# Taking the products of constants out of TensorE's stream at four entries of a two-block transformer kernel

## The chip, the cores and the metric

One Trainium2 chip, one core of it. The metric is device time in microseconds (us) of one execution; lower is better. The kernel before takes 3098.3 us (median of three runs, 3098.27 to 3100.63).

## What is computed

Two transformer blocks, one behind the other, on 1024 tokens of 1024 features in float32. The first has a mixer (windowed pooling and sparse attention with a top-256 selection), a cross-attention to 256 memory rows and a gated feed-forward part of width 2816. The second has two kinds of attention (4 latent heads, 4 differential heads) and a feed-forward part of width 4096. Cut to its frame:

```python
h = _rmsnorm(x, norm_mix_pre)
x = x + _rmsnorm(_mixer_sublayer(h, w_in, ...), norm_mix_post)
h = _rmsnorm(x, norm_mem_pre)
x = x + _rmsnorm(_memory_cross_attention(h, mem, ...), norm_mem_post)
h = _rmsnorm(x, norm_ffn_pre)
x = x + _rmsnorm(_swiglu(h, w_gate_up, w_down), norm_ffn_post)
...
x = x + jnp.concatenate([o_mla, o_diff], axis=-1) @ w_out[layer]
h = _rmsnorm_2(x, mlp_norm_w[layer])
x = x + jnp.square(jax.nn.relu(h @ w_up[layer])) @ w_down[layer]
```

## The kernel before, in words

The order of every engine's work is written out by hand, with counting semaphores between the engines; nothing schedules it. Activations lie transposed in SBUF, as 8 tiles of 128 features by 1024 tokens. A weight matrix comes in slabs of 128 by 1024, two at a time. Each operand of a large product is split into a high part that TensorE takes as it is and a low part with the rest; `product` (L1157 to L1159) then issues three passes of 128 rows by 512 tokens: high by high, low by high, high by low. `tile` (L1164) accumulates one output tile over its 8 feature tiles, 48 passes. `over_features` (L1207) sums over the partitions by a product with `ones`; the norms are built on it.

At several places a stage begins with the first two slabs side by side: for each feature tile k, TensorE waits for the low part of that tile from DVE, then issues 12 passes (two slabs, two halves of the tokens, three passes). Four of these places are the subject here. In the order of the program:

1. The first entry (L1228 to L1250): TensorE waits for the constants, issues 41 products of `ones` by `ones` into a PSUM bank that nobody reads, waits for the first two slabs, and then for the low part of the input's first tile (`x_raw_lo`, L2885 on DVE). At k = 7 stands the product that sums the squares of the input (`acc` by `ones`, L1207).
2. The entry to the memory queries (`first_tiles`, called at L1490): behind the totals of the squares (L1207) come 22 products of `ident` by `ones` (`kept_busy`, L1178), then the slabs' wait, then the wait for `normed_lo` (L2866 on DVE).
3. The entry to the first feed-forward part (`first_tiles`, called at L1610): behind the total of `acc` (L1207) come 40 such products, then the wait for `ffn_in_lo` (L3115 on DVE).
4. The entry to the second block's output projection (L1855): behind the last product of the attention (L1827) TensorE waits for the last attention result on DVE (`o_stage`, L3530), issues 16 such products, then waits for `o_all_lo` (L3567 on DVE).

A product of float32 operands runs as two passes in the trace, so the 119 products are 238 passes of 128 rows by 128 columns. They signal no semaphore, and what they write is overwritten. TensorE works in order: what stands behind them waits until they are through.

Of the kernel before, what the change touches and what calls it, by code (L numbers as in the profile page):

```python
# [24 lines left out]
P = 128  # L25
# [96 lines left out]
def program(nc, t):  # L122

    out = t["out"]
    with ExitStack() as ctx:
# [16 lines left out]
        def small(name, shape, dt=F32):  # L142
            size = int(np.prod(shape[1:])) * (2 if dt == BF16 else 4)
            here = place[0]
            place[0] += -(-size // 32) * 32
            return at(name, here, shape, dt)
# [10 lines left out]
        ident = small("ident", [P, P])  # L157
        ident16 = small("ident16", [P, P], BF16)
        tri = small("tri", [P, P])
        ones = small("ones", [P, P])  # L160
# [14 lines left out]
        def pair(name, offset, shape):  # L175

            size = int(np.prod(shape[1:])) * 4
            return at(name + "_hi", offset, shape, F32R), at(name + "_lo", offset + size, shape, F32R)
# [58 lines left out]
        ffn_in = pair("ffn_in", AR, [P, KT, S])  # L237
# [68 lines left out]
        ps = ctx.enter_context(nc.psum_tensor("ps", [P, 8, HALF], F32))  # L306

        def wide(slot):

            return ps[:, 2 * slot:2 * slot + 2, :].rearrange("p b n -> p (b n)")  # L310
# [842 lines left out]
        def _(pe):  # L1153
            def product(out, stationary, moving, start, stop):

                (sh, sl), (mh, ml) = stationary, moving
                nc.tensor.matmul(out, sh, mh, start=start, stop=False)  # L1157
                nc.tensor.matmul(out, sh, ml, start=False, stop=False)  # L1158
                return nc.tensor.matmul(out, sl, mh, start=False, stop=stop)  # L1159

            def weight(s, b, width=P):
                return w_hi[s][:, b:b + width], w_lo[s][:, b:b + width]

            def tile(s, first, src, kt, slot, between=None, late=(None,)):  # L1164


                out = wide(slot)
                for k in range(kt):
                    if k == late[0]:
                        pe.wait_ge(*late[1:])  # L1170
                    for n in range(0, S, HALF):
                        last = product(out[:, n:n + HALF], weight(s, first + k * P),
                                       (src[0][:, k, n:n + HALF], src[1][:, k, n:n + HALF]), k == 0, k == kt - 1)
                    if between and k == 1:
                        between()
                return last

            def kept_busy(products):  # L1178

                for _ in range(products):  # L1180
                    nc.tensor.matmul(ps[:, 2, 0:P], ident[:], ones[:], start=True, stop=True)

            def first_tiles(slabs, name, src, busy=22, totals=False):

                tiles, before = PRE[name]
                kept_busy(busy)
                for s in range(2):
                    pe.wait_ge(w_split, SLABS[slabs][0] + s + 1)
                for k in range(tiles):
                    if totals and k:  # L1190
                        total_tile(name, k - 1, 3)
                    if totals and k == tiles - 1:
                        total_tile(name, k, 3)
                    pe.wait_ge(n_lo, before + k + 1)
                    for s in range(2):
                        for n in range(0, S, HALF):
                            last = product(wide(s)[:, n:n + HALF], weight(s, k * P),
                                           (src[0][:, k, n:n + HALF], src[1][:, k, n:n + HALF]), k == 0, k == tiles - 1)
                        if k == tiles - 1:
                            last.then_inc(w_used, 1)  # L1200
                        elif k == 3 and s == 0:
                            last.then_inc(front_used, 1)
# [12 lines left out]
            def total_tile(name, k, slot=2):  # L1215

                tiles, before = PRE[name]
                pe.wait_ge(n_sq, before + k + 1)
                over_features(wide(slot), tmp[k % 2], ones[:], k == 0, k == tiles - 1).then_inc(
                    n_sum if k == tiles - 1 else n_added, 1)  # L1220
# [5 lines left out]


            pe.wait_ge(dve_consts, 1)  # L1228
            for _ in range(41):
                nc.tensor.matmul(ps[:, 2, 0:P], ones[:], ones[:], start=True, stop=True)  # L1230
            for s in range(2):
                pe.wait_ge(w_split, s + 1)
            for k in range(KT):
# [17 lines left out]
            def half_by_half(n):  # L1251

                pe.wait_ge(front_split, FRONT_FIRST.index(n) + 1)
                return KT // 2, w_split, n + 1
# [84 lines left out]
            for n in range(4):  # L1339
                last = nc.tensor.matmul(ps[:, 4 + n, :], flip[:], bias[:, 2 * n:2 * n + 2, :].rearrange("p h u -> p (h u)"),  # L1340
                                        start=True, stop=True)
            last.then_inc(flipped, 1)
            pe.wait_ge(bias_done, 1)
            for n in range(3):
                last = nc.tensor.matmul(ps[:, 4 + n, :], flip[:],
                                        bias_2[:].rearrange("p h u -> p (h u)")[:, n * HALF:(n + 1) * HALF],
                                        start=True, stop=True)
# [140 lines left out]
            pe.wait_ge(mkv_hi, 2)  # L1488
            pe.wait_ge(mkv_lo, 1)
            first_tiles("mem_query", "mem_pre", normed)  # L1490
            for n in range(2, MEM_HEADS):
                s = SLABS["mem_query"][0] + n
# [114 lines left out]
                    last.then_inc(w_used, 1)  # L1607

            pe.wait_ge(y_free, 2 + 2 * KT)
            first_tiles("ffn", "ffn_pre", ffn_in, 40, True)  # L1610
            tile(0, 0, ffn_in, KT, 2, late=half_by_half(s0 + 2)).then_inc(w_used, 1)
            pe.wait_ge(w_split, s0 + 4)
            pe.wait_ge(n_rs, 5)
# [240 lines left out]

            s0 = SLABS["out_2"][0]  # L1855
            pe.wait_ge(a_out, GROUPS)
            kept_busy(16)
            for s in range(2):
                pe.wait_ge(w_split, s0 + s + 1)
            for k in range(KT):  # L1860
# [2124 lines left out]
```

## Time and profile before

| | |
|---|---|
| time, median of three runs | 3098.3 us |
| time of the profiled execution | 3097.81 us |
| span of the profiled execution (first to last instruction) | 3096.0 us |
| outside the span | 1.8 us |
| TensorE (PE) busy | 2968.7 us (96%) |
| DVE / POOL / ACT busy | 2024.1 / 1614.1 / 1240.3 us |
| mean granted TensorE clock, of full speed | 0.987 |

The profile is of one execution. PE is TensorE's matmul stream, DVE VectorE, ACT ScalarE, POOL GpSimd. A line such as L1181 is that of the program below; a helper's line stands for every call of it. The granted clock is a share of full speed, 1.00 at 2.4 GHz and 0.50 at 1.2 GHz. A pass is pipelined: the next starts before its end, so the distance between starts (the pitch) is what a pass costs, and the duration is longer.

### The profile page before, as it was taken

What the parts mean: (1) busy time and instruction counts of PE and PEld (TensorE: products, weight loads), DVE (VectorE), ACT (ScalarE), POOL (GpSimd) and SP (SyncE); (2) the same over time, 40 slices, a digit from 0 to 9 for tenths busy, and PEclk for the clock granted to TensorE, in tenths of its full rate; (3) what the DMA queues carried; (4) which work ended last, traced back from release to release, by engine and by line L of the source; (5) the groups of instructions that cost most, each with busy time, mean ns of one, the idle gap of its engine ahead of it and who ended that gap; (6) DMA issues with size and microseconds to landing.
All of it is one profiled execution on the core that took longest, in us unless ns stands there. A gap on an engine that the chain in (4) does not pass through costs nothing. (4 is left out here: it accounts for less than half of the span.)

```text
span 3096.0 us, 39493 instructions
## 1 busy us (share of the span) xinstructions
PE 2968.7 (96%) x12980; PEld 2323.8 (75%) x12980; DVE 2024.1 (65%) x2971; ACT 1240.3 (40%) x1988; POOL 1614.1 (52%) x1019
## 2 busy tenths in 40 slices
PE   9999998999999999999899999999999999999997
PEld 7787785668877678888788677578666788877886
DVE  7899965646354677777648632455984766675648
ACT  4322215620234544444222432345775467662221
POOL 3254333324441378888678334463001477777877
PEclk9999999999999999999999999999999999999999
DMA  3122310025110244444885122633422267788774
GB/s 125 35 92 99 146 51 14 1 89 203 55 67 22 89 153 163 163 166 163 327 305 179 50 82 109 187 99 82 101 74 102 85 256 262 264 310 340 265 256 175
DMA packets 156607, 449.30 MB, mean 145 GB/s; under 512 B 17084, under 2 KB 28516, under 8 KB 155720
## 3 DMA queue, kind: packets, MB, share of 16 engines
q1 hardware_dynamic: 128656, 369.68, 34.1%
q10 hardware_dynamic: 27832, 78.08, 6.8%
q8 instruction: 69, 1.13, 0.1%
q14 instruction: 50, 0.41, 0.0%
HBM read 298.25 MB, written 148.13 MB: 144 GB/s over the span
## 5 line engine op out<-in xcount | busy, mean ns | idle before, releaser
L850 POOL TENSOR_TENSOR left_lo<-part_in,left_hi 128x512 fp32r<-128x512 f32 x414 | 576.0, 1405 | 252.3 <-ACT left_hi L2675 89.8
L739 POOL TENSOR_TENSOR w_hi<-w_raw,zero 128x1024 fp32r<-128x1024 f32 x70 | 134.1, 1916 | 492.5 <-PE ps L1159 487.6
L845 POOL TENSOR_TENSOR part_in<-part_in,part_in 128x512 f32<-128x512 f32 x252 | 359.1, 1425 | 35.1 <-DMA part_in<-mlp_weights_dram 14.5
L742 POOL TENSOR_TENSOR w_lo<-w_raw,w_hi 128x1024 fp32r<-128x1024 f32 x70 | 194.8, 2783 | 5.5
L1157 PE MATMUL ps<-h_hi,w_hi 128*128 128x512 f32 x480 | 188.4, 393 | 5.9 <-DVE h_lo L2866 5.9
L1159 PE MATMUL ps<-h_hi,w_lo 128*128 128x512 f32 x480 | 187.4, 390 | 0.0
L1158 PE MATMUL ps<-h_lo,w_hi 128*128 128x512 f32 x480 | 187.3, 390 | 0.0
L769 POOL TENSOR_TENSOR w_hi<-w_raw,zero 128x512 fp32r<-128x512 f32 x5 | 8.4, 1677 | 324.0 <-PE ps L1159 324.0
L1157 PE MATMUL ps<-down_t,left_hi 128*128 128x512 f32 x432 | 170.6, 395 | 6.7 <-POOL left_lo L850 3.2
L1158 PE MATMUL ps<-down_t,left_hi 128*128 128x512 f32 x432 | 169.6, 393 | 0.0
L1159 PE MATMUL ps<-down_t,left_lo 128*128 128x512 f32 x432 | 169.5, 392 | 0.0
L2959 DVE MATCH_REPLACE8 score<-top,score 128x1024 f32<-128x1024 f32 (+2 forms) x192 | 166.7, 876 | 0.0
L2955 DVE MAX8 top<-score 128x8 f32<-128x1024 f32 (+2 forms) x192 | 161.0, 880 | 0.0
L2695 ACT ACTIVATE left_hi<-part_in 128x512 fp32r<-128x512 f32 x96 | 59.2, 630 | 201.3 <-PE ps L1159 175.5
L2328 ACT ACTIVATE left_hi<-part_in 128x512 fp32r<-128x512 f32 x140 | 84.8, 626 | 117.8 <-PE ps L1159 44.7
L1157 PE MATMUL ps<-sums_hi,left_hi 128*128 128x512 f32 x320 | 125.8, 393 | 1.6 <-DVE block_first L3222 1.1
L1159 PE MATMUL ps<-sums_hi,left_lo 128*128 128x512 f32 x320 | 124.7, 390 | 0.0
L1158 PE MATMUL ps<-sums_lo,left_hi 128*128 128x512 f32 x320 | 124.6, 389 | 0.0
L1157 PE MATMUL ps<-normed_hi,w_hi 128*128 128x512 f32 x272 | 116.4, 428 | 6.5 <-DVE normed_lo L3366 4.3
L830 POOL TENSOR_TENSOR mix_rows<-mix_rows,stat 128x128 f32<-128x128 f32 (+7 forms) x48 | 55.0, 1146 | 113.3 <-DVE stat L3000 113.0
L1157 PEld LDWEIGHTS ps<-h_hi,w_hi 128*128 128x128 f32 x480 | 90.4, 188 | 26.9 <-DVE h_lo L2866 8.1
L1159 PE MATMUL ps<-normed_hi,w_lo 128*128 128x512 f32 x272 | 106.8, 393 | 0.0
(605 smaller groups left out, 8743.6 us busy)
## 6 DMA issues: line engine op xcount, KB each, us to landing
w_raw<-weights_dram SPq DMA_DIRECT2D x102, 512.0 KB, 3.2
part_in<-ffn_weights_dram SPq DMA_DIRECT2D x144, 256.0 KB, 3.3
part_in<-mlp_weights_dram SPq DMA_DIRECT2D x144, 256.0 KB, 4.6
mlp_parts_scratch<-part_t SPq DMA_DIRECT2D x64, 512.0 KB, 4.6
down_t<-mlp_parts_scratch SPq DMA_DIRECT2D x64, 512.0 KB, 6.3
ffn_parts_scratch<-part_t SPq DMA_DIRECT2D x44, 512.0 KB, 4.6
down_t<-ffn_parts_scratch SPq DMA_DIRECT2D x44, 512.0 KB, 6.3
mlp_parts_scratch<-part_b SPq DMA_DIRECT2D x32, 512.0 KB, 4.9
```

What stands on the lines that cost most here:

```text
L739: nc.gpsimd.tensor_tensor(w_hi[s][:], raw[s][:], zero[:, 0:1].broadcast_to([P, 1024]), ALU.add).then_inc(w_rounded, 1)
L742: nc.gpsimd.tensor_tensor(w_lo[s][:], raw[s][:], w_hi[s][:].bitcast(F32), ALU.subtract).then_inc(w_split, 1)
L830: nc.gpsimd.tensor_tensor(row, row, mix_stat(unit, 5).broadcast_to([P, n]), ALU.mult).then_inc(probs_ready, 1)
L845: tt(part_in[p][dst][:], part_in[p][dst][:], part_in[p][other][:], ALU.add).then_inc(left_summed, 1)
L850: tt(lo[:], src[:], hi[:].bitcast(F32), ALU.subtract).then_inc(w_split, 1)
L1157: nc.tensor.matmul(out, sh, mh, start=start, stop=False)
L1158: nc.tensor.matmul(out, sh, ml, start=False, stop=False)
L1159: return nc.tensor.matmul(out, sl, mh, start=False, stop=stop)
L2328: nc.scalar.activation(left[i % 4][0][:], part_in[p][RAW_OF_UP[i]][:], ACT.Copy).then_inc(w_rounded, 1)
L2695: nc.scalar.activation(left[j % 4][0][:], src[:], ACT.Copy).then_inc(w_rounded, 1)
L2955: nc.vector.max(top8[:, e, :], sc).then_inc(dve_step, 1)
L2959: nc.vector.match_replace(sc, top8[:, e, :], sc, TAKEN).then_inc(dve_step, 1)
```

## The change

It deletes the products of constants and the helper that issues them, at all four places, with the argument that gave their number. Every wait stays.

```diff
-            def kept_busy(products):
-
-                for _ in range(products):
-                    nc.tensor.matmul(ps[:, 2, 0:P], ident[:], ones[:], start=True, stop=True)
-
-            def first_tiles(slabs, name, src, busy=22, totals=False):
+            def first_tiles(slabs, name, src, totals=False):
 
                 tiles, before = PRE[name]
-                kept_busy(busy)
                 for s in range(2):
                     pe.wait_ge(w_split, SLABS[slabs][0] + s + 1)
...
             pe.wait_ge(dve_consts, 1)
-            for _ in range(41):
-                nc.tensor.matmul(ps[:, 2, 0:P], ones[:], ones[:], start=True, stop=True)
             for s in range(2):
                 pe.wait_ge(w_split, s + 1)
...
-            first_tiles("ffn", "ffn_pre", ffn_in, 40, True)
+            first_tiles("ffn", "ffn_pre", ffn_in, True)
...
             pe.wait_ge(a_out, GROUPS)
-            kept_busy(16)
             for s in range(2):
                 pe.wait_ge(w_split, s0 + s + 1)
```

TensorE at place 3, before (the number behind a name is a buffer's, the brackets are the semaphores waited for; `norm_lo` is the one that `ffn_in_lo` raises):

```order
L1207 MATMUL ps<-acc,ones 128x512 [waits norm_post_added]
L1207 MATMUL ps<-acc,ones 128x512
L1181 MATMUL ps<-ones,ident 128x128 [waits y_free]
L1181 MATMUL ps<-ones,ident 128x128 x39
L1157 MATMUL ps<-ffn_in_hi,w_hi_51 128x512 [waits norm_lo,w_split]
L1158 MATMUL ps<-ffn_in_lo,w_hi_51 128x512
L1159 MATMUL ps<-ffn_in_hi,w_lo_53 128x512
```

And the same place with the change:

```order
L1201 MATMUL ps<-acc,ones 128x512 [waits norm_post_added]
L1201 MATMUL ps<-acc,ones 128x512
L1157 MATMUL ps<-ffn_in_hi,w_hi_51 128x512 [waits w_split,norm_lo,y_free]
L1158 MATMUL ps<-ffn_in_lo,w_hi_51 128x512
L1159 MATMUL ps<-ffn_in_hi,w_lo_53 128x512
```

The first product of the stage now stands directly behind the total and takes over the wait that the deleted products had. Nothing else has changed its place. At place 4 it is the same, before:

```order
L1827 MATMUL ps<-diagonal,ones 128x512 [waits attn_diagonal]
L1181 MATMUL ps<-ones,ident 128x128 [waits attn_out]
L1181 MATMUL ps<-ones,ident 128x128 x15
L1157 MATMUL ps<-o_all_hi,w_hi_51 128x512 [waits heads_lo,w_split]
L1158 MATMUL ps<-o_all_lo,w_hi_51 128x512
```

With the change (`heads_lo` is raised by `o_all_lo`, `attn_out` by `o_stage`):

```order
L1819 MATMUL ps<-diagonal,ones 128x512 [waits attn_diagonal]
L1157 MATMUL ps<-o_all_hi,w_hi_51 128x512 [waits w_split,heads_lo,attn_out]
L1158 MATMUL ps<-o_all_lo,w_hi_51 128x512
```

The wait for the attention's last result has moved to the first product of the projection, which waits for `o_all_lo` as before.

## Rows read from the trace of the kernel before

**Rows 1.** One line's instructions, L1181: count, shortest, median and longest duration in ns.

```profile
L1181 PE MATMUL ps<-ones,ident x156: 273/275/422, 881.2 to 2347.2; 128*128 128x128 f32 x156
```

**Rows 2.** The same view of L1230, 1.1 to 5.9 us.

```profile
L1230 PE MATMUL ps<-ones x22: 392/421/580, 1.1 to 5.7; 128*128 128x128 f32 x22
```

**Rows 3.** Timeline at place 1: start, duration, engine, line [idle before, released by].

```profile
1.10 11.73 PE L1230 MATMUL ps<-ones 128*128 128x128 f32 x82 [1.10 <-DVE ones L2878]
...
11.60 2.48 DVE L2885 SCALAR_TENSOR_TENSOR x_raw_lo<-x_in,cols,x_raw_hi 128x1024 fp32r<-128x1024 f32 x2
...
13.03 0.47 PE L1157 MATMUL ps<-x_raw_hi,w_hi 128*128 128x512 f32 x1 [0.20 <-DVE x_raw_lo L2885]
...
35.90 1.12 ACT L1997 ACTIVATE acc<-ps,eps 128x1024 f32<-128x1024 f32 x1 [9.01 <-PE ps L1207]
```

**Rows 4.** Timeline at place 2.

```profile
876.05 5.31 PE L1207 MATMUL ps<-tmp,ones 128*128 128x512 f32 x12
881.20 5.07 PE L1181 MATMUL ps<-ones,ident 128*128 128x128 f32 x44
...
886.04 1.23 DVE L2866 TENSOR_TENSOR normed_lo<-tmp,normed_hi 128x1024 fp32r<-128x1024 f32 x1
...
887.41 0.47 PE L1157 MATMUL ps<-normed_hi,w_hi 128*128 128x512 f32 x1 [1.14 <-DVE normed_lo L2866]
```

**Rows 5.** Timeline at place 3.

```profile
1022.13 2.83 PE L1207 MATMUL ps<-acc,ones 128*128 128x512 f32 x4 [3.11 <-DVE acc L2858]
1024.75 9.96 PE L1181 MATMUL ps<-ones,ident 128*128 128x128 f32 x80
...
1032.23 1.28 DVE L3115 SCALAR_TENSOR_TENSOR ffn_in_lo<-x,cols,ffn_in_hi 128x1024 fp32r<-128x1024 f32 x1
...
1034.46 0.48 PE L1157 MATMUL ps<-ffn_in_hi,w_hi 128*128 128x512 f32 x1
```

**Rows 6.** Timeline at place 4.

```profile
2343.65 3.84 PE L1181 MATMUL ps<-ones,ident 128*128 128x128 f32 x32 [0.78 <-DVE o_stage L3530]
...
2345.16 1.23 DVE L3567 TENSOR_TENSOR o_all_lo<-o_in,o_all_hi 128x1024 fp32r<-128x1024 f32 x1 [1.57 <-ACT o_all_hi L2633]
...
2347.24 0.48 PE L1157 MATMUL ps<-o_all_hi,w_hi 128*128 128x512 f32 x1
```

**Rows 7.** Stretches behind the four places: length, PE busy (passes), granted clock, DMA.

```profile
13.03:52.23 39.20, 39.19 (x164) 1.00 0.27 97
887.41:909.56 22.15, 22.14 (x96) 1.00 0.00 1
1034.46:1076.00 41.54, 41.54 (x155) 1.00 0.21 84
2347.24:2370.89 23.65, 23.65 (x91) 1.00 0.07 23
```

**Rows 8.** The same view of four stretches at the low clock, each soon after an idle PE.

```profile
1081.16:1084.58 3.42, 3.42 (x10) 0.50 0.34 122
2024.22:2030.08 5.86, 5.86 (x14) 0.50 0.21 65
2446.72:2449.90 3.18, 3.18 (x8) 0.50 0.00 0
2461.04:2466.98 5.94, 5.94 (x14) 0.50 0.12 48
```

**Rows 9.** Timeline of PE around one idle wait, at either clock.

```profile
1073.80 0.39 PE L1157 MATMUL ps<-ffn_in_hi,w_hi 128*128 128x512 f32 x1
...
1075.61 0.39 PE L1159 MATMUL ps<-ffn_in_hi,w_lo 128*128 128x512 f32 x1
1079.66 0.50 PE L1157 MATMUL ps<-ffn_in_hi,w_hi 128*128 128x512 f32 x1 [3.65 <-POOL w_lo L776]
...
1081.55 0.63 PE L1158 MATMUL ps<-ffn_in_lo,w_hi 128*128 128x512 f32 x1
...
1083.68 0.63 PE L1157 MATMUL ps<-ffn_in_hi,w_hi 128*128 128x512 f32 x1
```

**Rows 10.** Who PE waited for, whole span: total, times, longest, in us.

```profile
PE ps L1157 <- DVE h_lo L2866: 5.9, 4, 3.8
PE ps L1157 <- ACT rows L2570: 5.3, 1, 5.3
...
PE ps L1157 <- DVE normed_lo L3366: 4.3, 1, 4.3
...
PE ps L1157 <- DVE qm_lo L3074: 3.5, 2, 2.4
```

## The prediction

> **What bounds the kernel now.** The question is local, so I read the trace place by place and not the page's shares. First the two lines that go away: 156 passes of L1181, most of them 275 ns long [rows 1], and 82 of L1230. Then the timeline at each place, for three things: when the last real work before the passes ends, when the operand arrives for which the next real product waits, and when that product starts. Then the stretches behind the places, to see who sets the pace there. Last, stretches at the low clock, to price a restart after idleness.
>
> At place 1 the passes run from 1.10 to 12.83 us; the first low part is ready at about 12.84 (half of a pair that starts at 11.60 and takes 2.48), and the first product starts at 13.03 [rows 3]. At place 2 the totals end at 881.36, the passes run to 886.27, the operand lands at 886.04 + 1.23 = 887.27, and the product starts at 887.41, 0.14 later [rows 4]. Neither start is set by the passes. At place 3 the total ends at 1024.96 and the operand lands at 1032.23 + 1.28 = 1033.51, but the passes run on and the product starts only at 1034.46 [rows 5]. At place 4 TensorE's last work ends at 2342.87 (the 0.78 of idleness before 2343.65), the operand lands at 2345.16 + 1.23 = 2346.39, and the product starts at 2347.24, behind the passes [rows 6]. So at places 3 and 4 the passes hold the products back.
>
> Behind all four places PE is busy without a gap for 39.2, 22.1, 41.5 and 23.7 us at full clock [rows 7]: its own passes set the pace there, and a slower start is not hidden by a wait inside the stage.
>
> **The change, term by term.**
>
> *Earlier starts.* With the same 0.14 us from operand to product, place 3 starts at 1033.65 instead of 1034.46, a gain of 0.81; place 4 at 2346.53 instead of 2347.24, a gain of 0.71. Places 1 and 2 gain nothing. Together -1.5 us. The other 29 of some 31 us of passes (11.73 + 5.07 + 9.96 + 3.84) cost nothing: they stand in time in which TensorE would wait.
>
> *The idleness left behind.* PE would be idle for 13.0 us at place 1 (from the start), 887.41 - 881.36 = 6.05 at place 2, 1033.65 - 1024.96 = 8.7 at place 3 and 2346.53 - 2342.87 = 3.7 at place 4. What that does to the clock shows elsewhere in the trace. PE waits 3.65 us up to 1079.66, runs at full speed until 1081.16, and then 3.42 us at a clock of 0.50, that is 1.2 GHz [rows 8, 9]. Behind the 5.3 us wait for ACT's rows, from 2024.22 on, it runs 5.86 us at 0.50; two more restarts show 3.18 and 5.94 [rows 8, 10]. The kernel's very first passes have a median of 421 ns against 275 later [rows 1, 2], so the program also begins at the low level.
>
> *What a microsecond at the low level costs.* At the full clock eight starts lie 1.81 us apart, 0.226 each (1073.80 to 1075.61); at the low one five lie 2.13 apart, 0.426 each (1081.55 to 1083.68) [rows 9]. Per us at the low level 1 - 0.226/0.426 = 0.47 us is lost.
>
> *The price of a restart.* The trace shows no restart at the four places themselves, so it is bounded by the others: 3.18 us at the low level costs 1.5, 5.94 costs 2.8 [rows 8]. For places 1 to 3, whose idleness is as long as the longest in the trace or longer, either end is seen and nothing tells which comes; I take the middle, 4.55 us, 2.1 each. Place 4 with 3.7 us of idleness is nearest to the restart at 1079.66 with 3.65, so 3.42 us, 1.6. Together 3 x 2.1 + 1.6 = +8.0 us.
>
> The Trainium skill says of this ("TensorE: Matmul & The Clock Gate", Part 1: The HAM clock gate) that the throttled clock is the default, and that the number of slow matmuls after a start differs between runs of one kernel, 6, 11 or 14 being seen, so that one should not fit to a count. This trace agrees in so far as one execution shows 8 passes in one stretch and 14 in two others [rows 8]. An estimate by that page's extremes, 6 and 14 passes at 0.2 us, would make the four restarts 4.8 to 11.2 us and the sum +3.3 to +9.7.
>
> *What becomes of the lateness.* At place 1 the sum of squares stands behind seven tiles' products on PE, and ACT, idle for 9.01 us, starts the norm only when it is there [rows 3]; the later wait for `h_lo` (3.8 us, [rows 10]) hangs on that norm. The wait for `qm_lo` behind place 2 and that for POOL's `w_lo` behind place 3 are likewise ended by engines that work on what PE delivered or used up. So I let all of it through to the end.
>
> **Sum:** +8.0 - 1.5 = +6.5 us. Against the profiled execution's own 3097.81 (span 3096.0 and 1.8 around it) this gives 3104.3; that execution is 0.5 below the median of 3098.3, to which the forecast is +6.0, or 0.19%. About 0.2%, 6.2 us, is what a measurement of this kernel can tell from no change, so the forecast lies almost on that line.
>
> **The rivals.**
>
> *Every restart is a long one.* With 5.94 us at the low level at each place the sum is 4 x 2.8 - 1.5 = +9.7, 3107.5. For it: two of four rows. Against it: the other two, and the place with the shorter idleness.
>
> *Every restart is a short one.* 4 x 1.5 - 1.5 = +4.5, 3102.3. This and the forecast are one mechanism; it decides on which side of 0.2% the result falls.
>
> *The lateness is swallowed.* PE waits for other engines soon behind three of the places, at `h_lo` 3.8, `qm_lo` 2.4 and `w_lo` 3.65 us [rows 9, 10]. If what ends those waits were set by DVE, POOL or a transfer alone, and not by PE's products, then up to 2.8 us late at a place would only shorten the next wait. Then the price of the restarts goes and at most the 1.5 us of earlier starts stays: 3096.3 to 3098.3, not slower. It decides from the point where the releasing engine is itself idle for want of PE's result; ACT's 9.01 us [rows 3] speaks against it at place 1.
>
> *The passes don't do what they are there for.* If the clock stayed at full speed through 6 or 9 us of idleness, again only the -1.5 would be left, 3096.3. All four rows of low clock speak against it [rows 8].
>
> **How the numbers follow.** One mechanism, restarts at 1.2 GHz, has 88%: 18% for long ones throughout (slower by over 0.2%), 70% for a mix around +6.0 or short ones, which I split 29 above the line and 41 below. The two rivals that end at no loss have 10% together, 8 within 0.2% and 2 faster by it (3096.3 is 0.06% below; it would need noise or a gain not listed). The last 2% are for something faster that I don't see. So slower 0.47, same 0.49, faster 0.04. The predicted time is 3104.3. The range reaches down to 3101.0, somewhat under four short restarts because the runs before themselves differ by 2.4 us, and up to 3107.5, four long ones; under 3101.0 lie the no-loss rivals, over 3107.5 further lateness.
>
> **What would show it.** Right: PE idle for some 12, 6, 8.7 and 3.7 us at the four places; a granted clock of 0.50, or a pitch of 0.43 us, in the first 3 to 6 us of the products behind each; the first product of place 3 about 8.7 us after the total's end and that of place 4 about 3.7 after the attention's, both 0.7 to 0.8 sooner relative to it than before; the next stages later by the sum so far. Wrong: a clock of 1.00 right behind the idleness; the lateness gone after the next wait on DVE or POOL; or PE idle for longer than the operands explain.

## The result, and the profile after

| | before | after |
|---|---|---|
| median of 16 runs each, us | 3096.27 (3091.43 to 3100.63) | 3102.72 (3095.46 to 3108.38) |
| profiled execution, us (span) | 3097.81 (3096.0) | 3102.92 (3101.1) |
| mean granted clock of PE | 0.987 | 0.984 |

The ratio is 1.002 with a 95% interval of 1.0013 to 1.0027: the change costs +4.0 to +8.4 us, and the two medians lie 6.45 apart. The kernel is slower, by about what the forecast said (+6.0). The middle lies on the 0.2% line that the chances were split at, so these runs don't tell on which side of that line it falls.

The timeline of the kernel after, at the four places (start, duration, engine, line, [idle before, released by]; the change shortens the file, so L1207 is now L1201, L2885 L2876, L2866 L2857, L3115 L3106, L3567 L3558):

```profile
13.02 0.77 PE L1157 MATMUL ps<-x_raw_hi,w_hi 128*128 128x512 f32 x1 [13.02 <-DVE x_raw_lo L2876]
...
14.01 0.63 PE L1159 MATMUL ps<-x_raw_hi,w_lo 128*128 128x512 f32 x1
...
14.44 0.63 PE L1157 MATMUL ps<-x_raw_hi,w_hi 128*128 128x512 f32 x1
...
890.52 0.77 PE L1157 MATMUL ps<-normed_hi,w_hi 128*128 128x512 f32 x1 [6.05 <-DVE normed_lo L2857]
...
1029.51 3.51 PE L1201 MATMUL ps<-acc,ones 128*128 128x512 f32 x4 [3.11 <-DVE acc L2849]
...
1040.30 1.28 DVE L3106 SCALAR_TENSOR_TENSOR ffn_in_lo<-x,cols,ffn_in_hi 128x1024 fp32r<-128x1024 f32 x1
...
1041.72 0.77 PE L1157 MATMUL ps<-ffn_in_hi,w_hi 128*128 128x512 f32 x1 [8.69 <-DVE ffn_in_lo L3106]
...
1073.85 3.59 PE L1201 MATMUL ps<-tmp,ones 128*128 128x512 f32 x8
...
2349.16 1.23 DVE L3558 TENSOR_TENSOR o_all_lo<-o_in,o_all_hi 128x1024 fp32r<-128x1024 f32 x1 [1.57 <-ACT o_all_hi L2624]
...
2350.54 0.55 PE L1157 MATMUL ps<-o_all_hi,w_hi 128*128 128x512 f32 x1 [3.67 <-DVE o_all_lo L3558]
```

PE is idle for 13.02, 6.05, 8.69 and 3.67 us. Each first product starts 0.14 to 0.15 us behind its operand: 1040.30 + 1.28 = 1041.58 against 1041.72 at place 3, 2349.16 + 1.23 = 2350.39 against 2350.54 at place 4. There the passes had held it until 0.95 and 0.85 behind [rows 5, 6].

Stretches of PE in the kernel after (length, busy and passes, granted clock, DMA share, GB/s). The first four are the slow starts behind places 1 to 4, the last three the stretches that answer to [rows 7] at places 1, 2 and 4:

```profile
13.02:15.90 2.88, 2.88 (x7) 1.00 1.01 420
890.52:896.70 6.18, 6.18 (x15) 0.50 0.00 0
1041.72:1046.88 5.16, 5.16 (x12) 0.50 0.44 179
2350.78:2354.18 3.40, 3.40 (x9) 0.50 0.40 145
13.02:53.68 40.66, 40.66 (x164) 1.00 0.26 93
890.52:915.48 24.96, 24.95 (x96) 0.88 0.00 1
2350.54:2375.77 25.23, 25.23 (x88) 0.93 0.06 21
```

Behind places 2 to 4 the granted clock is 0.50, the 1.2 GHz level. At place 1 the clock column reads 1.00, but the passes are 0.43 us apart (14.01 to 14.44), the pitch of the low level [rows 9]: at this program's start one has to read the pitch and not the column. It is not the transfers that slow these passes: before, PE did 13 passes in the same three microseconds under the same DMA load, where it now does 7.

```profile
13.03:16.00 2.97, 2.97 (x13) 1.00 1.00 412
```

The same 164 passes of place 1 take 40.66 us instead of 39.20, the 96 of place 2 24.96 instead of 22.15.

Where the lateness of this execution comes from, place by place, against the execution of before. One more row of before is needed, of the next total behind place 3, to which 1073.85 above answers:

```profile
1064.22 3.59 PE L1207 MATMUL ps<-tmp,ones 128*128 128x512 f32 x8
```

| | from, to (before; after) | later by |
|---|---|---|
| place 1 | 13.03 to 52.23; 13.02 to 53.68 | +1.5 |
| between | to 887.41; to 890.52 | +1.7 |
| place 2 | to 909.56; to 915.48 | +2.8 |
| between | to 1022.13; to 1029.51 | +1.5 |
| place 3 | to 1064.22; to 1073.85 | +2.2 |
| between | to 2342.87, PE's last work at place 4; to 2350.54 - 3.67 = 2346.87 | -5.6 |
| place 4 | to 2370.89; to 2375.77 | +0.9 |
| rest | to 3096.0; to 3101.1 | +0.2 |

The four places give +7.4, the rest of the program -2.3. The largest item of that rest is the wait for POOL's `w_lo`: 3.65 us before, with 3.42 us at the low clock behind it [rows 8, 9], together 3.65 + 0.47 x 3.42 = 5.3. In the execution after, PE doesn't wait there at all. The last section shows that it comes in some executions and stays away in others, whatever the edit.

The +1.7 and +1.5 ahead of it are draws of the clock at waits that the change doesn't touch. In each of the two intervals the execution after has 3.41 us more at 0.50, about 1.6 us lost: ahead of place 2 by a longer stretch near 480 (first before, then after; a further one of 3.41 stands near 310 before and near 514 after), ahead of place 3 by one more, from 947.90 to 951.31. The trimmed kernel of the next section, with all four fillings, has the long stretch too (17.07 us, from 483.24 on).

```profile
477.01:490.66 13.65, 10.31 (x40) 0.50 0.11 38
```

```profile
480.27:497.34 17.07, 13.86 (x49) 0.50 0.09 32
```

### The profile page after: what moved, and what is told of

The parts are those of the page before. It is cut to its first block, busy times and chain, and to the rows that moved or that the text cites. A ratio compares the mean times of both kernels' runs of the same rounds, so it can differ in the third digit from the quotient of the medians.

```text
span 3101.1 us, 39020 instructions
## 1 busy us (share of the span) xinstructions
PE 2948.4 (95%) x12742; PEld 2299.0 (74%) x12742; DVE 2025.2 (65%) x2971; ACT 1240.8 (40%) x1988; POOL 1610.5 (52%) x1019
## 4 chain that ended last, share of the span: by engine, by line
PE 67%; issue 10%; POOL 9%; DVE 9%; ACT 3%; DMA 1%; SPq 0%; POOLq 0%; ACTq 0%; DVEq 0%
PE ps L1157 18%; PE ps L1159 18%; PE ps L1158 18%; POOL left_lo L850 5%; POOL part_in L845 3%; PE ps L1201 2%; PE ps L1392 2%; PE ps L1808 1%; PE ps L1796 1%; PE ps L1382 1%; DVE sums_t L3275 1%; PE ps L1781 1%; PE ps L1782 1%; DVE tmp L2863 1%; DVE score L2925 0%
## 5 line engine op out<-in xcount | busy, mean ns | idle before, releaser
L1158 PE MATMUL ps<-normed_lo,w_hi 128*128 128x512 f32 x272 | 108.2, 398 | 0.0
```

## The experiments

Times are medians; each kernel is compared with runs of the kernel before on the same chip. None leaves out any of the reference's computation.

| kernel | runs, median us | kernel before | ratio, 95% interval | in us |
|---|---|---|---|---|
| none_at_12 | 8, 3108.21 | 24, 3100.08 | 1.0024, 1.0013 to 1.0034 | +4.0 to +10.5 |
| none_at_34 | 11, 3101.0 | the same 24 | 1.0009, 0.9998 to 1.002 | -0.6 to +6.2 |
| trimmed | 11, 3097.46 | the same 24 | 0.9995, 0.9986 to 1.0005 | -4.3 to +1.6 |
| short_at_2 | 1, 3095.93 | the same 24 | a single run | |
| more | 9, 3091.3 | 15, 3101.72 | 0.9975, 0.9964 to 0.9985 | -11.2 to -4.7 |
| more2 | 7, 3091.02 | the same 15 | 0.9971, 0.996 to 0.9983 | -12.4 to -5.3 |
| seven | 10, 3091.85 | 15, 3100.59 | 0.9973, 0.9963 to 0.9983 | -11.5 to -5.3 |

**Half of the change: places 1 and 2 alone.** They had no earlier start to gain, so this is the price of two restarts, and the test of the rival by which waits swallow the lateness.

```diff
-            for _ in range(41):
-                nc.tensor.matmul(ps[:, 2, 0:P], ones[:], ones[:], start=True, stop=True)
...
-            first_tiles("mem_query", "mem_pre", normed)
+            first_tiles("mem_query", "mem_pre", normed, 0)
```

> Passes taken out at places 1 and 2 alone, kept at 3 and 4. By the theory of the clock (each restart after the idleness runs 3 to 6 us at 0.50 and all of it reaches the end): PE idle 13.0 and 6.05 us there, products at a pitch of 0.43 us behind both, and two restarts at 2.1 us with nothing gained, +4.2 us against the kernel before (+3 to +5.5). By the rival that later waits swallow the lateness: 0 to +1. By a rival in which the loss lies in places 3 and 4 alone: 0.

Measured: +7.4 us by the ratio, +4.0 at the least, above the +3 to +5.5 that were expected. Behind place 1 the passes are 0.43 us apart (14.30 to 14.73). Its stretch behind place 2:

```profile
896.23:902.36 6.13, 6.13 (x15) 0.50 0.00 0
```

That is the 6.18 of the kernel after again. The swallowing rival falls, and with it the one by which places 3 and 4 alone cost: two restarts alone cost at least 4 us at the end of the program. The +4.2 of the theory lies at the lower end of the interval, and the middle is more than two restarts explain. The profiled execution also ran 17 us at 0.53 from 487 on, but that is the stretch near 480 of the kernels above, with and without passes. Whether the removal makes slow stretches at other waits likelier, or these eight runs met many of them, isn't settled.

**The other half: places 3 and 4 alone,** where the earlier starts work against the restarts.

```diff
-            first_tiles("ffn", "ffn_pre", ffn_in, 40, True)
+            first_tiles("ffn", "ffn_pre", ffn_in, 0, True)
...
-            kept_busy(16)
```

> Passes taken out at places 3 and 4 alone, kept at 1 and 2. Clock theory: two restarts, 2.1 and 1.6 us, less the earlier starts of 0.8 and 0.7, so +2.2 us (+1 to +4); together with the run without passes at 1 and 2 it makes up the whole change. Rival, swallowed lateness: -1.5 to 0.

Measured: +2.8, with an interval that reaches from -0.6 to +6.2: it holds the forecast, and it doesn't exclude that this part is swallowed. The two halves add up to +10.2, against +6.2 for the whole; with intervals 6.5 and 6.8 us wide that is no contradiction, but that the halves make up the whole isn't shown. The low stretches are there, 5.03 and 2.99 us:

```profile
1035.47:1040.50 5.03, 5.03 (x12) 0.50 0.51 208
2348.23:2351.22 2.99, 2.99 (x7) 0.50 0.62 175
```

**The earlier starts alone:** all four fillings stay, but those of places 3 and 4 are cut so that they end at the operand.

```diff
-            first_tiles("ffn", "ffn_pre", ffn_in, 40, True)
+            first_tiles("ffn", "ffn_pre", ffn_in, 35, True)
...
-            kept_busy(16)
+            kept_busy(12)
```

> All passes kept, but 35 products instead of 40 at place 3 and 12 instead of 16 at place 4, so that the last ends just before the operand lands. Clock theory: granted clock 1.00 behind both places as before, the products start 0.8 and 0.7 us sooner after the last real work, -1.5 us. Rival: already the remaining gap or the smaller number lets the clock fall, then +1 to +3. A rival in which the passes do not hold the products back: 0.

Measured: -1.6 us by the ratio, from -4.3 to +1.6, so the runs don't separate the earlier starts from nothing. The timeline of this kernel shows the edit at work, at place 3 and place 4:

```profile
1030.52 9.06 PE L1181 MATMUL ps<-ones,ident 128*128 128x128 f32 x70
...
1037.99 1.28 DVE L3115 SCALAR_TENSOR_TENSOR ffn_in_lo<-x,cols,ffn_in_hi 128x1024 fp32r<-128x1024 f32 x1
...
1039.42 0.47 PE L1157 MATMUL ps<-ffn_in_hi,w_hi 128*128 128x512 f32 x1
...
2345.43 1.23 DVE L3567 TENSOR_TENSOR o_all_lo<-o_in,o_all_hi 128x1024 fp32r<-128x1024 f32 x1 [1.57 <-ACT o_all_hi L2633]
...
2346.81 0.47 PE L1157 MATMUL ps<-o_all_hi,w_hi 128*128 128x512 f32 x1
```

Both products start 0.15 us behind the operand (1039.27 and 2346.66), and the stretches of 4 us from there on are at full clock:

```profile
1039.42:1043.42 4.00, 4.00 (x17) 1.00 0.54 219
2346.81:2350.81 4.00, 4.00 (x16) 1.00 0.41 135
```

So each product starts about 0.8 and 0.7 us sooner behind its operand than before, as the forecast had it, without the restart.

**A filling that ends too soon.** Place 2 with 8 products (16 passes) instead of 22 (44): the work stands at the beginning of the wait, and the end stays empty.

```diff
-            first_tiles("mem_query", "mem_pre", normed)
+            first_tiles("mem_query", "mem_pre", normed, 8)
```

> Place 2 with 8 products instead of 22: they end some 4.2 us before normed_lo lands, the rest as before. Clock theory: a gap of 4.2 us is longer than any that kept the full clock, so 3 to 6 us at 0.50 behind it and a start of the next stage 1.5 to 2.8 us later. Rival: any work at the beginning of the wait is enough, then a clock of 1.00 behind the gap and no loss. One look; its total time tells nothing of 2 us.

The timeline of PE, then its stretches from the first product on:

```profile
883.81 1.95 PE L1181 MATMUL ps<-ones,ident 128*128 128x128 f32 x16
890.02 0.47 PE L1157 MATMUL ps<-normed_hi,w_hi 128*128 128x512 f32 x1 [4.27 <-DVE normed_lo L2866]
```

```profile
890.42:893.84 3.42, 3.42 (x10) 0.50 0.00 0
893.84:897.00 3.16, 3.16 (x16) 1.00 0.00 0
```

With 4.27 us idle behind them, 16 passes at the start of the wait didn't keep the clock in this execution: 3.42 us at 0.50 follow. The stretch is shorter than the 6.18 and 6.13 without any passes, but the stretches behind the four places vary from 2.9 to 6.2 us anyway, so one execution doesn't show whether the 16 passes helped in part. The single time says nothing at this size.

**More of the same.** If a restart costs about 2 us, the other long waits of the kernel before pay as well. From the trimmed kernel on, six more waits are filled, each with products of the same two constants into a PSUM bank that is free at that time; where the bank comes free late, a wait stands ahead of them.

```diff
-            def kept_busy(products):
+            def kept_busy(products, bank=2):
...
-                    nc.tensor.matmul(ps[:, 2, 0:P], ident[:], ones[:], start=True, stop=True)
+                    nc.tensor.matmul(ps[:, bank, 0:P], ident[:], ones[:], start=True, stop=True)
...
+            kept_busy(11, 7)
             for q in range(4):
...
+            pe.wait_ge(y_free, 1 + 2 * KT)
+            kept_busy(13, 0)
             total_added(1)
...
+                        if busy:
+                            pe.wait_ge(n_rs, 5)
+                            kept_busy(busy, 6)
                         pe.wait_ge(*late[1:])
...
-            tile(0, 0, ffn_in, KT, 2, late=half_by_half(s0 + 2)).then_inc(w_used, 1)
+            tile(0, 0, ffn_in, KT, 2, late=half_by_half(s0 + 2), busy=15).then_inc(w_used, 1)
...
+            kept_busy(18, 6)
...
+                    if unit == 2:
+                        kept_busy(22, 7)
                     if unit >= 2:
...
+                    if ready and i == 2 and k == 3:
+                        pe.wait_ge(x_added, 3 * KT + 7)
+                        kept_busy(17, 4)
```

> The trimmed kernel, and such products put into six more waits of PE: 11 before the sparse attention, 13 before the total of mem_out, 15 between the halves of the first feed-forward tile that waits for POOL, 18 before the second block's first products, 22 before the third unit of its attention, 17 before the feed-forward wait at 2461 of the kernel before. Clock theory: where PE's own passes set the pace behind such a wait, the low stretches there (3.4 at 1023, 3.4 at 1081, 3.4 at 1723, 5.9 at 2024, 5.9 at 2461) go, at 0.47 us saved per us, some 10 us, and with the trimmed 1.5 about -11 us against the kernel before (-6 to -15). Rival, swallowed lateness: other engines set the pace, -1 to -3. Rival, passes only hold products back: 0 or slower.

Measured: 0.9975, or -7.8 us: faster than the kernel before, within what was expected, somewhat short of its middle.

**Two waits further:** ahead of the third pooled group and of the last feed-forward.

```diff
+                if i == 2:
+                    pe.wait_ge(gate_free, 17)
+                    kept_busy(9, 2)
...
+                if first:
+                    pe.wait_ge(x_added, 3 * KT + 5)
+                    kept_busy(10, 0)
                 pe.wait_ge(*((x_added, 3 * KT + 5) if first else (post_done, 7 * c + post_0 - 2)))
```

> The same with 9 products more before the third pooled group (PE idle 2.4 us at 307) and 10 before the last feed-forward part (2.8 at 2444). Clock theory: the low stretch behind 309.7 goes, 1.6 us, and the one behind 2446.7, up to 1.5, so -1 to -3 us against the run with six waits filled. Rival: at these two the next wait swallows it, 0.

Measured: 0.9971, or -9.0 us. Its interval overlaps that of the kernel ahead of it, so what the two further waits bring isn't shown in time. In the traces the two stretches behind them, 3.41 us at 0.50 each from 310.50 and 2440.42 on with six waits filled, are gone: the clock is 1.00 from 300 to 320 and from 2435 to 2455. What the fillings do is plain in the trace of this kernel, in PE's timeline ahead of one product and in the stretches behind three filled waits:

```profile
2012.16 5.07 PE L1184 MATMUL ps<-ones,ident 128*128 128x128 f32 x44
2017.55 0.50 PE L1157 MATMUL ps<-head_part,head_part 128*128 128x512 f32 x1 [0.32 <-ACT rows L2588]
```

```profile
2017.55:2023.41 5.86, 5.58 (x23) 1.00 0.21 54
2452.50:2458.50 6.00, 5.44 (x23) 1.00 0.25 77
1080.77:1086.77 6.00, 6.00 (x26) 1.00 0.37 111
```

They are the products that ran at 0.50 from 2024.22, 2461.04 and 1081.16 on before [rows 8]; now PE stands idle for 0.32 us ahead of the first instead of 5.3 [rows 10], and the clock is 1.00. The mean clock of the execution is 0.991 instead of 0.987.

**One of them out again:** the last kernel without the 15 products ahead of the `w_lo` wait, which comes only in some executions.

```diff
-            tile(0, 0, ffn_in, KT, 2, late=half_by_half(s0 + 2), busy=15).then_inc(w_used, 1)
+            tile(0, 0, ffn_in, KT, 2, late=half_by_half(s0 + 2)).then_inc(w_used, 1)
```

> The run with eight more waits filled, less the 15 products between the halves of the first feed-forward tile. There POOL's w_lo took 8.2 us in half of the executions profiled so far and 1.3 in the others, so PE waits 3.65 us or not at all; the 15 products save about 1.6 us in the one case and hold PE back by up to 3.4 in the other. So without them 0 to -2 us against the run with eight, and -9 to -12 against the kernel before. Rival: the low stretch behind that wait comes often enough for the products to pay, then +1 against the run with eight.

Measured: 0.9973, or -8.4 us, short of the -9 to -12 that were expected, though the interval reaches into them; it is not to be told from the kernel with them. In its profiled execution the wait is there, 3.65 us, and the low clock is back behind it:

```profile
1083.30:1086.30 3.00, 3.00 (x9) 0.50 0.56 175
```

In the kernel with the 15 products the same wait left 1.00 behind it (1080.77 to 1086.77 above). They do what they are there for; what that is worth in time, over executions with the wait and without, stays open.

## Why the prediction was right, step by step

*The idleness and the earlier starts.* The forecast had 13.0, 6.05, 8.7 and 3.7 us idle, and 0.14 us from operand to product; the trace has 13.02, 6.05, 8.69, 3.67 and 0.14 to 0.15. The trimmed kernel shows the two earlier starts without restarts. This is shown.

*The price of a restart.* The forecast took 4.55 us at the low level for places 1 to 3 and 3.42 for place 4. The four stretches are 2.9, 6.2, 5.2 and, with the first product's end, 3.6, which at 0.47 per us make 1.4 + 2.9 + 2.4 + 1.7 = 8.4 against 8.0. The sum was right and the single places were not: place 1, with the longest idleness, had the shortest slow start, and 2.9 and 6.2 lie just outside the bounds of 3.18 and 5.94 that the forecast took from other waits. That a short one and a long one evened out is luck, as no row told which would come where. The two rivals of all long and all short restarts were both wrong, since the lengths are mixed, as the middle between the ends assumed. The Trainium skill ("TensorE: Matmul & The Clock Gate", Part 1) has the number of slow matmuls differ between runs of one kernel; the trace agrees in so far as the number differs within one execution, 7, 15, 12 and 9 slow passes behind the four places. The 6 and 14 that the forecast called the page's extremes are not: the same section also gives about 16 for products of 512 columns, and the 15 lies below that.

*Place by place.* With the earlier starts the forecast was 2.1, 2.1, 1.3 and 0.9; the table has 1.5, 2.8, 2.2 and 0.9. At place 3, 0.7 of it isn't the change's: the total ahead of the idleness took 3.51 us instead of 2.83 [rows 5], behind the same wait of 3.11, and 2.59 in the trimmed kernel.

*What becomes of the lateness.* "So I let all of it through to the end" was the step with the weakest ground. Behind places 1 and 2 the traces bear it out: the waits for `h_lo` and `qm_lo` are as long after as before [rows 10], so they took nothing of the lateness.

```profile
PE ps L1157 <- DVE h_lo L2857: 5.9, 4, 3.8
...
PE ps L1157 <- DVE qm_lo L3065: 3.5, 2, 2.4
```

Behind place 4 the next wait, 1.99 us for the second `o_all_lo`, is also the same in both. For the wait behind place 3 the reason was half wrong. The wait for `w_lo` was taken for one that follows PE; POOL does start there when PE releases it, at 1069.28 before and 1078.91 after, 9.6 later like PE itself, but how long its operation on `w_lo` takes, 8.23 or 1.30 us, comes from elsewhere. So +7.4 at the places became +5.1 in this pair of executions, and the difference isn't lateness swallowed but a wait drawn differently. Over 16 runs a side such draws should even out, and +6.2 by the ratio lies between the two. For places 1 and 2 the experiment shows the lateness coming through to the end; for 3 and 4 the interval of the times leaves it open.

*The rivals without a loss.* Both fall. The clock didn't stay up through any of the four waits, and the whole interval of the ratio lies above 1.

*The level.* 3104.3 was 1.6 above the median measured, since the kernel before came out 2.0 lower in the 16 runs than in the three that the forecast had; the step from one kernel to the other was +6.0 against +6.45.

## What to carry to other kernels

At the four places a wait of several us on TensorE cost twice: once as idleness, and again 1.4 to 2.9 us in the work behind it. Dummy passes win the second part back if they stand up to the end of the wait and stop where the operand lands; passes at its beginning alone didn't keep the clock here, and passes beyond it hold the next product back by what they overrun, 0.7 to 0.8 us at two places in the traces. Before such passes are taken out or put in, look at each wait for the stretch behind it: the mean clock doesn't say where the loss lies, and it moves in its third digit only: 0.987, 0.984 and 0.991 for kernels 6 to 15 us apart.

## What the runs showed of the hardware

**Two engines, and one of them stands still.** At the first tile of the feed-forward, POOL's `w_lo` and a group of four DVE subtractions start 0.07 to 0.08 us apart, POOL first, in every execution that was profiled. Before, POOL and DVE, the timelines of the two engines:

```profile
1069.28 2.01 POOL L773 TENSOR_TENSOR w_hi<-w_raw,zero 128x512 fp32r<-128x512 f32 x1 [15.41 <-PE ps L1159]
1071.37 8.23 POOL L776 TENSOR_TENSOR w_lo<-w_raw,w_hi 128x512 fp32r<-128x512 f32 x1
...
1071.44 2.49 DVE L3155 TENSOR_TENSOR x<-x 128x512 f32<-128x512 f32 x4
1073.85 4.63 DVE L3149 TENSOR_TENSOR sums_lo<-x,sums_hi 128x1024 fp32r<-128x1024 f32 x4
1078.39 1.22 DVE L3145 TENSOR_TENSOR tmp<-tmp,ps 128x1024 f32<-128x1024 f32 x1
```

After, the same:

```profile
1080.99 1.30 POOL L776 TENSOR_TENSOR w_lo<-w_raw,w_hi 128x512 fp32r<-128x512 f32 x1
1082.24 2.35 POOL L739 TENSOR_TENSOR w_hi<-w_raw,zero 128x1024 fp32r<-128x1024 f32 x1
1084.67 2.73 POOL L742 TENSOR_TENSOR w_lo<-w_raw,w_hi 128x1024 fp32r<-128x1024 f32 x1
1087.36 1.74 POOL L845 TENSOR_TENSOR part_in<-part_in,part_in 128x512 f32<-128x512 f32 x1
...
1081.07 8.58 DVE L3146 TENSOR_TENSOR x<-x 128x512 f32<-128x512 f32 x4
```

Either POOL's operation of 1.30 us lasts 8.23, or DVE's four subtractions of 2.49 together last 8.58. In the first case POOL stands back while DVE goes through the eight instructions of its first two groups, whose operands all lie in SBUF, and ends with the ninth (1079.60 and 1079.61), which reads a product from PSUM (`ps`). In the second case the two engines take turns. One by one, the four subtractions are:

```profile
1081.07 1.77 DVE L3146 TENSOR_TENSOR x<-x 128x512 f32<-128x512 f32 x1
1082.76 2.38 DVE L3146 TENSOR_TENSOR x<-x 128x512 f32<-128x512 f32 x1
1085.06 2.89 DVE L3146 TENSOR_TENSOR x<-x 128x512 f32<-128x512 f32 x1
1087.87 1.78 DVE L3146 TENSOR_TENSOR x<-x 128x512 f32<-128x512 f32 x1
```

Each ends 0.55 us behind one of POOL's four operations (1082.29, 1084.59, 1087.40, 1089.10). In the first case PE waits 3.65 us where no passes stand in the wait, in the second not at all. Of the nine profiled executions five show the first (before, none_at_12, none_at_34, more2, seven) and four the second (after, trimmed, short_at_2, more), which follows no edit. The Trainium skill ("SBUF — State Buffer", SBUF: two separate sides) has an exclusive lock on a port pair that these two engines share, which goes to whoever starts first for a whole instruction. That one of the two stands still agrees, and in the second case it does so for one instruction at a time. That the pair goes to whoever starts first doesn't agree with the starts that the profile shows, since POOL is first by 0.07 to 0.08 us in both cases, and in the first it stands back for eight instructions. Why it goes one way or the other wasn't tried.

**Waits of 2 us sometimes lower the clock.** The same six products behind the same wait of 1.97 us take 2.84 us in one execution and 4.54 in another; first the kernel after, then the one without passes at places 1 and 2:

```profile
385.60 2.84 PE L1337 MATMUL ps<-bias,flip 128*128 128x512 f32 x6 [1.97 <-ACT bias L2122]
```

```profile
389.60 4.54 PE L1343 MATMUL ps<-bias,flip 128*128 128x512 f32 x6 [1.97 <-ACT bias L2129]
```

The long form stands in seven of the nine profiled executions (4.47 to 4.54), the trimmed kernel with all four fillings among them, and the short one in before and after, so the change doesn't explain it. A draw of this kind is 1.7 us, one of the `w_lo` kind about 5, and runs of one kernel differ by 9 us (3091.43 to 3100.63): a difference of 1 or 2 us, as those of single places here, is read from the trace and not from a pair of times.
